# Second block's input rows loaded behind the second weight chunk instead of the fourth

**Trace summary.** The page is one execution under the profiler, slowest core; times in us unless marked ns, Lnnn a source line. Parts: engine busy times, 40 slices in busy tenths (PEclk is TensorE's granted clock), DMA queues, the critical chain, the costliest instruction groups (busy, mean ns, idle before and its releaser), DMA issues.

```text
span 1193.4 us, 28137 instructions; the slowest of 8 cores (1181.2 to 1193.4 us)
## 1 busy us (share of the span) xinstructions
PE 1098.6 (92%) x11032; PEld 850.8 (71%) x11032; DVE 706.4 (59%) x1043; ACT 476.3 (40%) x765; POOL 175.6 (15%) x336
## 2 busy tenths in 40 slices
PE   4499989999899997999899998999979999699995
PEld 2377777777677776777677777777757787577782
DVE  2367876776455563565567777677734556455545
ACT  2144334333344352445443434344334445245433
POOL 2011121112111110111201112111211111011101
PEclk9899999999899998999999999999989999899998
DMA  9962644458934846565872263435794543733211
GB/s 161 176 139 88 139 136 84 84 109 132 213 111 111 175 94 169 114 137 114 165 150 90 71 144 138 87 79 112 121 205 124 127 116 97 177 86 111 77 43 71
DMA packets 71298, 145.43 MB, mean 122 GB/s; under 512 B 7264, under 2 KB 40928, under 8 KB 71136
## 3 DMA queue, kind: packets, MB, share of 16 engines
q1 hardware_dynamic: 37312, 108.83, 31.8%
q0 software_dynamic: 33856, 34.80, 22.6%
HBM read 115.57 MB, written 40.50 MB: 131 GB/s over the span
## 4 chain that ended last, share of the span: by engine, by line
PE 74%; DMA 11%; DVE 5%; issue 3%; ACT 3%; POOL 2%; SPq 2%; ACTq 0%; DVEq 0%; POOLq 0%
PE U L317 46%; PE U L350 14%; PE U L408 6%; DMA BIG<-XEB 5%; PE U L327 3%; DMA RING<-w_in 3%; PE HT L367 2%; SPq L1228 2%; DMA BIG<-sgu_ln_b 1%; ACT HB L531 1%; DMA y_p<-XT 1%; DMA XT<-xp 1%; DVE U L761 1%; POOL RING L1074 1%; PE ML L439 1%
## 5 line engine op out<-in xcount | busy, mean ns | idle before, releaser
L317 PE MATMUL U<-H,RING 128*128 128x256 bf16 (+1 forms) x6336 | 679.2, 267 | 19.5 <-DMA RING<-w_in 7.3
L317 PEld LDWEIGHTS U<-H,RING 128*128 128x128 bf16 x6336 | 589.0, 98 | 87.3 <-issue 22.9
L350 PE MATMUL U<-RING,YB 128*128 128x512 bf16 x1056 | 233.9, 379 | 1.1 <-DVE YB L793 0.9
L350 PEld LDWEIGHTS U<-RING,YB 128*128 128x128 bf16 x1056 | 102.8, 98 | 123.0 <-issue 3.8
L761 DVE SCALAR_TENSOR_TENSOR U<-U,SM,GPOST 128x1024 f32<-128x1024 f32 x68 | 87.8, 1291 | 48.5 <-POOL SM L1097 48.0
L519 ACT ACTIVATE H<-HT 128x1024 bf16<-128x1024 bf16 x68 | 69.8, 1026 | 82.9 <-PE HT L367 82.9
L751 DVE SCALAR_TENSOR_TENSOR HB<-XT,SM,GPRE 128x1024 bf16<-128x1024 f32 x68 | 84.5, 1282 | 24.8 <-POOL SM L1086 17.7
L1083 POOL TENSOR_SCALAR SM<-SM 128x2 f32<-128x2 f32 (+1 forms) x36 | 8.5, 236 | 600.7 <-ACT HB L531 600.7
L550 ACT ACTIVATE T<-U 128x1024 bf16<-128x1024 f32 x68 | 69.4, 1021 | 65.8 <-PE U L350 60.1
L408 PE MATMUL U<-BIG,WP 128*32 128x256 bf16 (+1 forms) x2304 | 70.8, 287 | 22.8 <-DMA BIG<-XEB 21.8
L764 DVE TENSOR_TENSOR XT<-XT,U 128x1024 f32<-128x1024 f32 x68 | 83.1, 1222 | 7.1
(11 more groups left out here) (95 smaller groups left out, 882.0 us busy)
## 6 DMA issues: line engine op xcount, KB each, us to landing
y_p<-XT SPq DMA_DIRECT2D x64, 512.0 KB, 4.0
RING<-w_in POOLq DMA_DIRECT2D x24, 1024.0 KB, 16.7
XT<-y_p SPq DMA_DIRECT2D x48, 512.0 KB, 5.6
BIG<-XEB SPq DMA_DIRECT2D x64, 287.0 KB, 5.0
XT<-xp SPq DMA_DIRECT2D x16, 512.0 KB, 6.0
RING<-w_out POOLq DMA_DIRECT2D x8, 1024.0 KB, 44.7
BIG<-XEB SPq DMA_DIRECT2D x8, 608.0 KB, 11.0
GPRE<-norm_pre SPq DMA_DIRECT2D x4, 512.0 KB, 8.6
```

The source lines that it names most:

```text
L317: ins = pe.matmul(u4(st, name)[:, g, :], lhsT=RING[:, slot(st, c), k, g * 128:(g + 1) * 128], rhs=H[:, st.si % 2, k, 0:st.n], start=(k == ...
L350: ins = pe.matmul(un(st, name)[:, hf * 512:(hf + 1) * 512], lhsT=y_in(st)[:, k, ti * 128:(ti + 1) * 128], rhs=RING[:, slot(st, 6 + hf), k, ...
```

**Old kernel.**

| What | Value |
|---|---|
| Median of 3 runs | 1225.12 us (1191.22 to 1294.57) |
| Profiled execution | 1194.45 us, span 1193.4 us on its slowest core |
| Spans of the 8 cores | 1181.2 to 1193.4 us |
| TensorE matmuls (PE) busy | 1098.6 us, 92% of the span |
| VectorE (DVE), ScalarE (ACT), GpSimd (POOL) busy | 706.4, 476.3, 175.6 us |
| HBM read over the whole span | 115.57 MB |
| DMA share in 20 to 45 us | 1.11 to 1.20 |
| PE busy in 45 to 50 us, in 60 to 130 us | 0 of 5 us, all of 70 us |

**Reference program.**

```python
def even_layer(x, hist_a, hist_b, start_pos, pre_g, post_g, w_in, w_out, conv_w, pool_w, pool_scale):
    h = rms_norm(x, pre_g)
    z = jnp.einsum("btd,de->bte", h, w_in)
    zb, zc, zh, ga, p, gb = jnp.split(z, 6, axis=-1)
    ya, new_a = short_conv_mixer(zb, zc, zh, ga, hist_a, conv_w)
    yb, new_b = multiscale_pool_mixer(p, gb, hist_b, pool_w, pool_scale, start_pos)
    o = jnp.einsum("bte,ed->btd", jnp.concatenate([ya, yb], axis=-1), w_out)
    return x + rms_norm(o, post_g), new_a, new_b
```

**Change tried.** SyncE's wait ahead of tiles 2 and 3 is for weight chunk 1 instead of chunk 3. The wait for chunk 7 ahead of tiles 4 and 5 stays, and so does everything else.

```diff
         x_load(1)
         gains(GPRE, norm_pre, 0, S.gpre)
         q.dma_start(out=PAR[:, :], in_=c_par).then_inc(*S.c_par.up("all", 16))
-        q.wait_ge(*RINGS[3].at(3))
+        q.wait_ge(*RINGS[1].at(1))
         x_load(2)
         x_load(3)
         q.wait_ge(*RINGS[7].at(7))
```

**Predicted.** The DMA engines were taken to bound the first 60 us; 5 to 6 us won at the second turn shrink to about 4 at the output projection and 1 at the third turn, 1194 becoming 1193; forecast 1194 us, range 1184 to 1232.

**After the run.** Change in run time: -0.25%.

The change makes the kernel faster by a quarter of a per cent: the median is 1188.52 us against 1191.62 us over 34 runs each, and the ratio is 0.9975 with a 95% interval of 0.9966 to 0.9984. That is 3.0 us less (1191.62 x 0.0025), with 1.9 to 4.1 us as the interval.

What follows compares the result with a forecast made beforehand.

Steps and rivals of the forecast that it cites:

- Delay of the weights: First block: the second block's rows share the DMA engines with chunks 2 and 3, which land some 3 to 4 us later.
- The second turn: Second block's rows, squared after the tap work that needs chunk 2, turn near 49 instead of 54.64: 5 to 6 us sooner.
- Chunks 5 and 7: Both land about when they did; chunk 5, near 56, holds TensorE once; output projection starts about 4 us before 78.48.
- The third turn: Third block's rows: tiles 4 and 5 wait for chunk 7, VectorE still begins at 83.07; turn moves by about 1 us.
- The carrying to the end: Behind the third block's turn TensorE is busy all the time, so 1 us reaches the end: 1194 becomes 1193.
- The way to slower: Rows take more from the weight queue; chunk 7 lands some 8 us later, delaying tiles 4 and 5: 1202 us.
- The rival: Gain unrelated to the third block's rows, from the weight queue ending sooner or later layers; rows later: 2 to 3 us faster.

**Why the prediction was right about the path and short on the size.**

The forecast was no measurable change, 1 us faster, and the time was 3.0 us faster (1.9 to 4.1 us).

The main cause of the outcome: TensorE waits less for the second block's rows. Before, it waited 11.74 us for them on core 1; after, 3.01 us, while weight chunk 3, which it needs first, came 3.35 us later, so their turn (TensorE's transposing of the normalised rows, L367) moved by 5.38 us. On the mean of the eight cores it moved from 54.04 to 48.54 us; 4.7 us of that reached the output projection of step 0, and 3.5 us got past the turn of the third block's rows, which follows that projection. Behind it the shift was kept unchanged for some 170 us, to 257 us. With the change kept and the third block's rows issued some 6 us later, behind the constants that stood after them, the kernel took 3.9 us more than before, although the second block's turn was still 5.2 us early (48.87 us): what the third turn lets through decides what the change is worth.

That the time lay inside the forecast range says little of the mechanism, since 1184 to 1232 us would have held a gain or a loss of several us alike. Point by point:

- *Delay of the weights.* "Some 3 to 4 us" for chunks 2 and 3: 2.72 and 3.35 us on core 1, 3.1 and 3.3 us on the mean of the cores. Right. The rows themselves landed near 36 us, as forecast.
- *The second turn.* "Near 49", 5 to 6 us sooner, because the squares of the rows stand behind ScalarE's tap work (L630), which needs chunk 2: 49.26 on core 1, with the square at 43.91 right behind the tap work at 42.30. The path is right. The agreement to 0.3 us is in part luck: the projection with chunk 2 took 5.97 us on core 1 where it had taken 3.65 (the granted clock from 24 to 44 us was 0.83, before 1.00), and the prediction has no term for that; chunk 2 came earlier than the 3 to 4 us allowed. On the mean of the cores that projection was 1.0 us longer. With the rows issued only behind chunk 2 the turn was no later (47.24 us on the mean), so in the change the rows' landing was not what set it.
- *Chunks 5 and 7.* Chunk 5 near 56 holding TensorE back once, and an output projection about 4 us sooner: 55.82 on core 1 and 4.7 us on the mean. Chunk 7 "about when it did": 0.45 us sooner on the mean, from 2.5 sooner to 2.3 later on the single cores. Right.
- *The third turn.* This is the step that failed. The prediction let it move by 1 us, since VectorE would "still begin" on the third block's rows at 83.07 and the first tile be ready 1 us ahead of the turn. It moved by 3.5 us on the mean, in two halves. First, the time in hand was read from core 1, which had the least: from VectorE's start to the turn there were 2.32 us on core 1, but 3.18 us on the mean, and 1.56 us were left after the change, when TensorE waited for the turn on five of the eight cores. So 1.62 us of slack were to be had. Second, VectorE's start was no fixed point: it moved 1.9 us (81.84 to 79.95). Before, the squares of the third block's rows followed the tap work without any wait for a transfer on core 0, at 78.34 behind 76.73, and on five others. Their rows had landed (on core 0 within 6.1 us of their issue near 69), ScalarE's program order held the squares, and that order is paced by TensorE, so it moved along until the rows' landing stopped it: after the change the first of these squares waits for its transfer on all eight cores, by 1.51 to 4.07 us. On core 1 it was not so: there the square had waited 0.75 us for its rows before, and it came 2.25 us sooner because the rows were issued 1.52 us earlier (69.23 against 70.75) and took less time to land. 1.62 and 1.9 make the 3.5; some 0.45 of the 1.9 is the earlier end of the wait for chunk 7, an estimate from the means.
- *The carrying to the end.* TensorE busy all the time behind the third turn, so that the shift reaches the end: the shift was carried to 257 us, to 0.1 us on each core. Busy all the time is not quite so: on core 1 TensorE worked 65.42 of the 70 us from 130 to 200 us, the same before and after, so that idle time moved along. Behind 257 us TensorE waits for other transfers (one of them held core 7 back 5.14 us before, near 316 us, and 1.17 us after), and the cores scatter by several us in every profile, the one after by -13.6 to +0.7 us at the end. What happens there was not looked into further; the measured 3.0 us agree with the 3.5 of the third turn within the interval.
- *The way to slower*, chunk 7 8 us later: it did not happen (0.45 us sooner).

The rival, that the gain was made elsewhere, falls with the third block's rows issued later: by that rival the kernel would have stayed 2 to 3 us faster than before, and it was 3.9 us slower (2.0 to 5.8); in the change itself the 3.5 us stand at the third turn already. With the third block's rows alone issued earlier, and the second block's as before, the ratio was 0.9996 (0.9981 to 1.0011) and the third turn stayed behind the output projection, so an earlier issue alone won nothing that the times show. With both blocks' rows early the wait at the third turn vanished, the turn stood 4.7 us ahead of before, and the kernel was 4.3 us faster (2.6 to 6.0). Whether that is better than the change alone stays open, since the intervals overlap.

The sharing of the DMA engines: with the rows in flight the weight queue slowed down and did not stop, chunk 2 coming 9.41 us behind chunk 1 on core 1 (34.78 - 25.37) instead of 7.01 (32.06 - 25.05). The Trainium skill, page "DMA: Bandwidth & Descriptors", section "Queues, rings and completion order", says that each DMA engine takes turns between the queues that have work, a packet at a time. The trace agrees with the taking of turns; single packets are not seen in it.

**What to carry to other kernels.**

Before a gain is written off at the next wait, look whether that wait's own inputs are fixed in time or only stand behind the same engine order: an instruction with no transfer wait ahead of it moves along with the engine that paces it, until its own transfer stops it. Read the slack on all cores, not on the slowest alone, which had the least here (2.32 us against a mean of 3.18). And a load is early enough when the work that stands ahead of its use, not its landing, ends last. Issuing it still earlier took time from what that work needed here: the projection with chunk 2 began at 34.45 us on the mean with the rows behind chunk 1 and at 31.37 with the rows behind chunk 2, and the kernel was no slower for the later issue.

**What the runs showed of the hardware that was not expected.**

The rows cost the weight stream less than their bytes. On core 1 chunks 2 and 3 together came 3.0 us later behind chunk 1 (42.60 - 25.37 against 39.25 - 25.05), by when the rows had landed, while the 1 MB of rows at the 156 GB/s of before would be some 6.7 us, an estimate. The engines moved 156 GB/s between 24 and 44 us before the change and 184 GB/s after, at a DMA share of 1.16 and 1.14; why they moved more at the same share stays open. The three views are busy time by stage: stretch, its length, busy time and count of the five engines, granted TensorE clock, DMA share, GB/s. Before, core 1:

```profile
24.00:44.00 20.00, 11.56 (x102) 9.48 (x99) 11.03 (x28) 3.76 (x6) 0.00 (x0) 1.00 1.16 156
```

After, core 1:

```profile
24.00:44.00 20.00, 11.69 (x84) 8.86 (x82) 7.70 (x20) 3.75 (x7) 0.00 (x0) 0.83 1.14 184
...
80.00:83.00 3.00, 1.50 (x15) 0.90 (x14) 2.34 (x2) 2.33 (x5) 2.02 (x3) 1.00 0.23 75
83.00:100.00 17.00, 17.00 (x163) 15.28 (x161) 13.11 (x19) 5.12 (x5) 3.30 (x5) 1.00 0.34 124
```

With the third block's rows late, core 1:

```profile
80.00:87.00 7.00, 0.31 (x2) 0.01 (x1) 1.52 (x2) 4.97 (x8) 1.53 (x4) 0.81 0.06 26
87.00:93.00 6.00, 5.99 (x41) 4.76 (x42) 5.21 (x5) 1.27 (x3) 4.12 (x5) 0.65 0.16 65
```

A wait of TensorE can cost more than its length. After the change's wait of 1.50 us at the third turn the clock stayed at its full level, 2.4 GHz (1.00 from 80 to 100 us), and the next projection took 3.66 us (from 82.73). After the 6.71 us with the rows late, the granted clock was 0.65 of that in the next 6 us, a mean between the levels of 2.4 and 1.2 GHz, and the same projection took 5.32 us (from 87.82).
